# Five changes of order on the engines of a two-layer decoder kernel

### What does this kernel compute?

```python
for i in range(DEPTH):                                   # DEPTH = 2, SEQ = 256, D_MODEL = 1024
    h = x @ w_in[i]
    q_g, k_g, v_g, r_g, a_g, q_d, k_d, v_d, gate_in = jnp.split(h, SPLIT_POINTS, axis=-1)
    log_a = log_sigmoid(a_g @ w_alpha_up[i] + b_alpha[i]) / GLA_TAU
    o = gla_chunked(q_g, k_g, v_g, log_a)                # 4 chunks of 64 tokens, a state between them
    o = rms_norm(o) * gla_norm[i]
    y_gla = (o * silu(r_g)) @ w_gla_o[i]
    y_att = dilated_branch(q_d, k_d, v_d, positions) @ w_att_o[i]      # rotary, 3 head groups
    g_gla, g_att = jnp.split(sigmoid(gate_in), N_BRANCH, axis=-1)
    mix = (g_gla * y_gla + g_att * y_att) @ w_out[i]
    x = layer_norm(DN_ALPHA * x + mix, ln1_g[i], ln1_b[i])
    y_moe = grouped_moe(x, w_router, b_router, w_e_gate[i], w_e_up[i], w_e_down[i])   # 16 experts, top 2
    x = layer_norm(DN_ALPHA * x + y_moe, ln2_g[i], ln2_b[i])
```

### What was edited?

Five things are moved. (1) The conversions of chunks 9 to 14 are done in halves of the contraction dimension, one half after each raw tile, and no longer whole after each second one. (2) VectorE makes the low part of chunk 22 after the low part of the attention output, and that of chunk 23 in two halves, after the first attention branch and after the last part of mix. (3) TensorE waits for the first state (`upd01`) ahead of the o tiles, and for the last one (`upd21`) ahead of the third. (4) In the second layer the second k tile is computed after the gate input `a`. (5) In each norm the first half of the row is centred and multiplied by the gain before VectorE waits for ScalarE's square root.

```diff
--- before.py
+++ after.py
@@ -216,11 +216,11 @@
     + [("an1", 2), ("yg0", 1), ("yg1", 1), ("yg2", 1), ("at0", 1), ("at1", 1), ("yg3", 1)]
     + [("ya0", 2), ("ya1", 2), ("mix0", 1), ("ya2", 2), ("mix1", 1), ("ya3", 2)]
     + [("mix2", 1), ("mix3", 1)]
-    + [s for t in range(TT) for s in ((f"mo0{t}", 2), (f"mo1{t}", 2), (f"ln1a{t}", 2), (f"ln1r{t}", 1),
-                                      (f"ln1n{t}0", 2), (f"ln1n{t}1", 2))]
+    + [s for t in range(TT) for s in ((f"mo0{t}", 2), (f"mo1{t}", 2), (f"ln1a{t}", 2), (f"ln1m{t}", 1), (f"ln1r{t}", 1),
+                                      (f"ln1n{t}0", 1), (f"ln1n{t}1", 2))]
     + [("x1T11", 1), ("part1", 1), ("logits", 2), ("order", 4), ("rated", 2), ("groups", 3), ("sel", 2), ("comb", 3),
        ("rank", 1), ("passes", 4)]
-    + [("ln2a", 3), ("ln2r", 1)] + [(f"ln2n{t}{c}", 2) for t in range(TT) for c in range(2)])
+    + [("ln2a", 3), ("ln2m", 1), ("ln2r", 1)] + [(f"ln2n{t}{c}", 2 if t or c else 1) for t in range(TT) for c in range(2)])
 
 
 
@@ -235,7 +235,8 @@
 PRODUCTS = ((0, 0), (0, 1), (1, 0))
 
 
-HIGH_HALVES, LOW_HALVES = (1, 18, 19, 20), (1, 17, 18, 19, 20)
+HIGH_HALVES = (1,) + tuple(range(9, 15)) + (18, 19, 20)
+LOW_HALVES = (1,) + tuple(range(9, 15)) + (17, 18, 19, 20, 23)
 
 
 def first_halves(which, layer, c):
@@ -752,13 +753,16 @@
                 pe.wait_ge(dve_done, D("x_lo"))
                 arrived(1)
                 ended("k0", two_tiles(6, parts(1), 0, xT))
-                ended("k1", two_tiles(7, parts(1), 1, xT))
+                if layer == 0:
+                    ended("k1", two_tiles(7, parts(1), 1, xT))
                 pe.wait_ge(dve_done, D("wa"))
                 for k in range(KT):
                     for n, (wi, xi) in enumerate(PRODUCTS):
                         mm = pe.matmul(bank[0:RANK, 2, 0:TOK], w_a16[:, wi, k, :], xT[:, k, xi, :],
                                        start=(k == 0 and n == 0), stop=(k == KT - 1 and n == 2))
                 ended("a", mm)
+                if layer:
+                    ended("k1", two_tiles(7, parts(1), 1, xT))
                 pe.wait_ge(small_landed, (layer + 1) * SMALL)
                 pe.wait_ge(act_done, A("aT"))
                 decay_inputs(0)
@@ -802,9 +806,11 @@
                         ended(f"upd{c}{j}", mm)
 
 
-                pe.wait_ge(dve_done, D("upd21"))
+                pe.wait_ge(dve_done, D("upd01"))
                 for b in range(4):
                     t = b // 2
+                    if b == 2:
+                        pe.wait_ge(dve_done, D("upd21"))
                     for i in range(2):
                         h, cols = 2 * (b % 2) + i, slice(i * DV, (i + 1) * DV)
                         values = v_g[:, t, h * DV:(h + 1) * DV]
@@ -1220,8 +1226,10 @@
                     for to, of in ((0, 1), (1, 0), (2, 3), (3, 2)):
                         act.activation(turned[to * 32:(to + 1) * 32, i % 2, :, :],
                                        halves(i % 2)[of * 32:(of + 1) * 32], ACT.Copy, scale=UNSCALE).then_inc(act_done, 1)
-                    if i % 2 == 1:
-                        high(9 + i // 2)
+                    if i:
+                        high_half(9 + (i - 1) // 2, (i - 1) % 2)
+                    if i == 11:
+                        high_half(14, 1)
                     if i == 3:
 
                         act.wait_ge(dve_done, D("oT3"))
@@ -1484,8 +1492,10 @@
                     V.tensor_tensor(dst, dst, rtmp, ALU.add).then_inc(dve_done, 1)
                     if i == 0:
                         low(dve, before, 8)
-                    if i % 2 == 1:
-                        low(dve, before, 9 + i // 2)
+                    if i:
+                        low_half(dve, layer, 9 + (i - 1) // 2, (i - 1) % 2)
+                    if i == 11:
+                        low_half(dve, layer, 14, 1)
                     if i == 1:
 
                         dve.wait_ge(act_done, A("r3"))
@@ -1560,8 +1570,7 @@
                             dve.wait_ge(act_done, A(f"at{qt}"))
                             av = att16[:, :, :, qt * P:(qt + 1) * P]
                             low_part((av[:, :, 0, :], av[:, :, 1, :]), quads(BANK[f"at{qt}"]), 1.0 / X_SCALE)
-                    if j % 2 == 1:
-                        low(dve, before, 22 + j // 2)
+                        low(dve, before, 22)
 
                 def attention_branch(j):
                     dve.wait_ge(*Pn(f"ya{j}"))
@@ -1579,6 +1588,7 @@
                     low_part((mv_[:, :, 0, :], mv_[:, :, 1, :]), mixT[:, 2 * j:2 * j + 2, :], MIX_SCALE)
 
                 attention_branch(0)
+                low_half(dve, layer, 23, 0)
                 attention_branch(1)
                 mix_low(0)
                 attention_branch(2)
@@ -1586,6 +1596,7 @@
                 attention_branch(3)
                 mix_low(2)
                 mix_low(3)
+                low_half(dve, layer, 23, 1)
 
                 dve.wait_ge(act_done, A("alpha_x"))
                 def mixed(c, t):
@@ -1604,16 +1615,24 @@
                     V.bn_aggr(mv[:, t, :], stats[:, t, :, :].rearrange("p c s -> p (c s)")).then_inc(dve_done, 1)
                     own(f"ln1a{t}", 1)
                     V.tensor_scalar(rstd[:, t:t + 1], mv[:, t, 1:2], LN_EPS, None, ALU.add).then_inc(dve_done, 1)
-                    dve.wait_ge(act_done, A(f"ln1{t}"))
-                    V.reciprocal(rstd[:, t:t + 1], rstd[:, t:t + 1]).then_inc(dve_done, 1)
-                    own(f"ln1r{t}")
                     dve.wait_ge(ln1_landed, (layer + 1) * 32)
-                    for c in range(2):
+
+                    def centred(c):
                         cols = slice(c * 512, (c + 1) * 512)
                         xv = x_nat[:, t, cols]
                         V.scalar_tensor_tensor(out=xv, in0=xv, scalar=mv[:, t, 0:1], in1=lnp[:, 0, cols],
                                                op0=ALU.subtract, op1=ALU.mult).then_inc(dve_done, 1)
-                        own(f"ln1n{t}{c}", 1)
+
+                    centred(0)
+                    dve.wait_ge(act_done, A(f"ln1{t}"))
+                    V.reciprocal(rstd[:, t:t + 1], rstd[:, t:t + 1]).then_inc(dve_done, 1)
+                    own(f"ln1r{t}")
+                    for c in range(2):
+                        cols = slice(c * 512, (c + 1) * 512)
+                        xv = x_nat[:, t, cols]
+                        if c:
+                            centred(c)
+                            own(f"ln1n{t}{c}", 1)
                         V.scalar_tensor_tensor(out=xv, in0=xv, scalar=rstd[:, t:t + 1], in1=lnp[:, 1, cols],
                                                op0=ALU.mult, op1=ALU.add).then_inc(dve_done, 1)
 
@@ -1633,18 +1652,25 @@
                         V.bn_aggr(mv[:, t, :], stats[:, t, :, :].rearrange("p c s -> p (c s)")).then_inc(dve_done, 1)
                     own("ln2a", 2)
                     V.tensor_scalar(rstd[:, :], mv[:, :, 1], LN_EPS, None, ALU.add).then_inc(dve_done, 1)
+                    dve.wait_ge(ln2_landed, dve.snap(passes_reg) * 32)
+                    apart(dve)
+
+                    def centred(t, c):
+                        cols = slice(c * 512, (c + 1) * 512)
+                        V.scalar_tensor_tensor(out=x_nat[:, t, cols], in0=bank[:, 2 * t + c, :], scalar=mv[:, t, 0:1],
+                                               in1=lnp[:, 0, cols], op0=ALU.subtract, op1=ALU.mult).then_inc(dve_done, 1)
+
+                    centred(0, 0)
                     dve.wait_ge(act_done, A("ln2"))
                     V.reciprocal(rstd[:, :], rstd[:, :]).then_inc(dve_done, 1)
                     own("ln2r")
-                    dve.wait_ge(ln2_landed, dve.snap(passes_reg) * 32)
-                    apart(dve)
                     for t in range(TT):
                         for c in range(2):
                             cols = slice(c * 512, (c + 1) * 512)
                             xv = x_nat[:, t, cols]
-                            V.scalar_tensor_tensor(out=xv, in0=bank[:, 2 * t + c, :], scalar=mv[:, t, 0:1],
-                                                   in1=lnp[:, 0, cols], op0=ALU.subtract, op1=ALU.mult).then_inc(dve_done, 1)
-                            own(f"ln2n{t}{c}", 1)
+                            if t or c:
+                                centred(t, c)
+                                own(f"ln2n{t}{c}", 1)
                             V.scalar_tensor_tensor(out=xv, in0=xv, scalar=rstd[:, t:t + 1], in1=lnp[:, 1, cols],
                                                    op0=ALU.mult, op1=ALU.add).then_inc(dve_done, 1)
```

### What does the profiler show before the change?

The page is one execution under the profiler, slowest core; times in us unless marked ns, Lnnn a source line. Parts: engine busy times, 40 slices in busy tenths (PEclk is TensorE's granted clock), DMA queues, the critical chain, the costliest instruction groups (busy, mean ns, idle before and its releaser), DMA issues.

```text
span 1561.5 us, 21410 instructions
## 1 busy us (share of the span) xinstructions
PE 1479.5 (95%) x9304; PEld 819.4 (52%) x9304; DVE 539.2 (35%) x718; ACT 465.4 (30%) x579; POOL 2.2 (0%) x7
## 2 busy tenths in 40 slices
PE   8999999999999989889999999999999999898896
PEld 7678588754334323324377785886544344333332
DVE  3748756640111011011156586657301110110112
ACT  4758656330000000000046696662210000000000
POOL 0000000000000000000000000000000000000000
PEclk9999999999999999999999999999999999999999
DMA  9626644879999999999956256367899999999995
GB/s 324 228 99 216 216 163 162 351 272 421 427 427 428 427 429 427 427 428 428 411 197 220 92 196 216 136 227 293 329 430 427 427 426 427 428 427 426 429 428 235
DMA packets 88830, 512.37 MB, mean 328 GB/s; under 512 B 13296, under 2 KB 13552, under 8 KB 63648
## 3 DMA queue, kind: packets, MB, share of 16 engines
q1 hardware_dynamic: 88160, 508.89, 80.7%
q10 hardware_dynamic: 576, 2.10, 0.3%
HBM read 509.92 MB, written 1.05 MB: 327 GB/s over the span
## 4 chain that ended last, share of the span: by engine, by line
PE 70%; DMA 21%; DVE 3%; ACT 3%; issue 2%; SPq 1%; DVEq 0%; ACTq 0%
PE bank L1033 29%; PE bank L675 18%; DMA ring<-in_w_e_up 10%; PE bank L691 9%; DMA area<-in_w_e_up 7%; PE bank L965 4%; PE bank L635 3%; DMA spare<-in_w_e_up 2%; PE bank L991 1%; PE bank L871 1%; PE bank L736 1%; ACT ring L1126 1%; PE bank L901 1%; SPq L512 1%; DMA ring<-in_w_in 1%
## 5 line engine op out<-in xcount | busy, mean ns | idle before, releaser
L1033 PE MATMUL bank<-ring,area 128*64 128x512 f32 x1952 | 432.7, 595 | 27.0 <-DMA ring<-in_w_e_up 9.9
L1033 PEld LDWEIGHTS bank<-ring,area 128*64 128x64 f32 x1952 | 137.6, 137 | 298.5 <-issue 254.3
L675 PE MATMUL bank<-xT,ring 128*128 128x256 f16 x2496 | 279.2, 273 | 3.8 <-ACT area L1221 2.5
L675 PEld LDWEIGHTS bank<-xT,ring 128*128 128x128 f16 x2496 | 241.8, 98 | 37.0 <-issue 4.4
L455 DVE SCALAR_TENSOR_TENSOR ring<-ring 128x4096 f16<-128x4096 f32 x36 | 159.2, 4423 | 66.0 <-ACT ring L1126 65.9
L1772 DVE TENSOR_TENSOR area<-bank,area 128x512 f32<-128x512 f32 x32 | 22.1, 691 | 460.8 <-PE bank L1033 460.8
L1033 PE MATMUL bank<-area 128*64 128x512 f32 x736 | 164.6, 594 | 12.0 <-DMA area<-in_w_e_down 5.1
L1126 ACT ACTIVATE ring<-ring 128x4096 f16<-128x4096 f32 x38 | 137.3, 3614 | 37.7 <-DMA ring<-in_w_in 25.3
L1754 DVE TENSOR_TENSOR x_nat<-x_nat,bank 128x512 f32<-128x512 f32 x56 | 36.0, 683 | 239.6 <-PE bank L991 239.6
L1033 PEld LDWEIGHTS bank<-area 128*64 128x64 f32 x736 | 52.3, 137 | 115.7 <-issue 97.4
L691 PE MATMUL bank<-ring,xT 128*128 128x512 f16 x480 | 105.8, 383 | 0.3 <-ACT area L1158 0.3
(11 more groups left out here) (195 smaller groups left out, 1082.3 us busy)
## 6 DMA issues: line engine op xcount, KB each, us to landing
ring<-in_w_e_gate SPq DMA_DIRECT2D x40, 2048.0 KB, 31.9
ring<-in_w_e_down SPq DMA_DIRECT2D x40, 2048.0 KB, 32.6
ring<-in_w_e_up SPq DMA_DIRECT2D x40, 2048.0 KB, 30.8
ring<-in_w_in SPq DMA_DIRECT2D x34, 2048.0 KB, 9.0
area<-in_w_e_gate SPq DMA_DIRECT2D x18, 2048.0 KB, 29.7
area<-in_w_e_up SPq DMA_DIRECT2D x14, 2048.0 KB, 23.5
area<-in_w_e_down SPq DMA_DIRECT2D x14, 2048.0 KB, 36.7
spare<-in_w_e_up SPq DMA_DIRECT2D x10, 2048.0 KB, 36.6
```

What stands on the lines that cost most here:

```text
L675: mm = pe.matmul(bank[:, b, half * TOK:(half + 1) * TOK], w[:, wi, k, col:col + P], rhs[:, k, xi, :], start=(k == 0 and n == 0), stop=(k = ...
L1033: mm = pe.matmul(bank[n * SLOTS:(n + 1) * SLOTS, b, :], lhs(k), weights(c, kk)[:, n * 512:(n + 1) * 512], start=(k == 0), stop=(k == KT - 1))
```

### How fast was the old version?

| | before |
|---|---|
| median of 3 runs | 1562.12 us (1561.6 to 1562.75) |
| the profiled execution: its time, its span | 1563.35 us, 1561.5 us |
| PE (TensorE) busy | 1479.5 us, 95% of the span |
| DVE (VectorE) busy | 539.2 us, 35% |
| ACT (ScalarE) busy | 465.4 us, 30% |
| DMA | 512.37 MB, 328 GB/s on average |
| chain that ended last | PE 70%, DMA 21%, DVE 3%, ACT 3%, issue 2% |

### What was expected?

The prediction took TensorE to bound the front of a layer and weight transfers the second half of the experts; its terms summed to 10.0 us less, giving 1552.3 us, range 1550.3 to 1556.0.

### Faster or slower?

The kernel now needs 0.81% less time.

The changed kernel takes 1549.74 us (median of 4 runs, 1549.01 to 1550.73), the kernel before 1561.86 us in the same comparison (4 runs, 1561.49 to 1562.75). The ratio is 0.9919, with a 95% interval of 0.9906 to 0.9932: about 12.1 us faster (10.6 to 14.7 by the interval), where 9.8 were forecast (1552.3, range 1550.3 to 1556.0).

The account below looks back on a forecast made before the run.

Parts of the forecast that it names:

- the low parts of chunks 22 and 23: Ahead of the out projection: attention output no longer behind chunk 22's pass, minus 2.3 us; mix ready before TensorE asks, minus 1.7.
- the norms: In each norm, 0.75 us of centring replaces gaps around the square root: about 0.25 us each, four times, minus 1.0.
- halves for chunks 9 to 14: Raw tiles: ScalarE reaches the fifth about 1.7 us earlier, removing TensorE's 1.3 us wait; minus 2.5 us over two layers.
- the o tiles: First two o tiles need only the first state; their 3.5 us of matmuls cover the chain's rest: minus 1.9 us.
- the k tile: Second layer only: the k tile between the gate input and its use covers 0.6 us of wait.
- the gain reaches the end: Expert weight stream becomes continuous only at TensorE's first expert weights, so time saved in front arrives nearly one for one.
- The prediction's strongest case against itself: Chunk 23's late second half holds out projection and expert prefetch: 2 to 4 us a layer back, possibly 1566 us.

### Why was the prediction right in its direction and too small?

The forecast was 9.8 us, from waits of TensorE that were to vanish; 12.1 us were measured (10.6 to 14.7). The waits that were to go did go, for all five parts, and the gain reached the end. What failed is the size of two terms: the one for the low parts of chunks 22 and 23, which counted TensorE's listed idle as the whole price of a wait (4.0 us forecast, 5.1 measured), and the one for the norms, which took 0.25 us each where about 0.5 came (1.0 forecast, about 2.1 measured). A stage below is the time between two marks in TensorE's timeline, in single profiles of each kernel.

**The main cause** is the order of VectorE's work ahead of the out projection. With the low parts of chunks 22 and 23 moved alone the kernel took 1557.81 us against 1563.08, 5.3 us of the 12.1. In each layer the stage ahead of the out projection became 1.47 us shorter (132.31 to 130.84) and the out projection itself 1.09 (22.06 to 20.97). The pass for chunk 23 (4.4 us, behind 3.6 us of conversion on ScalarE) had stood ahead of the mixing, and the pass for chunk 22 ahead of the attention output's low part. The two moves are one chain: with chunk 23's pass put back and chunk 22's left moved, both stages had their old lengths (132.32 and 22.06 us), as TensorE then only waited 1.31 us longer for mix; with chunk 22's pass put back and chunk 23's left moved, 1.29 us a layer were lost.

**The low parts: 4.0 us forecast, 5.1 measured.** The term added up TensorE's listed idle (2.3 us ahead of the attention branch and 1.7 for mix). In a stream of matmuls of the same kind a removed wait gave more: the stage ahead of the attention branch got 1.29 us longer when a wait of 1.14 came back, and the raw tiles gained 1.42 us for a wait of 1.26. The timeline gives the reason. The 96 matmuls of 128x256 take 10.64 us, so they start 0.109 us apart, but each is listed as 0.273 us long (0.216 and 0.379 us for 128x512). The listed idle begins only when the last one ends, 0.16 us after the next would have started in the stream. The Trainium skill's page "TensorE: Matmul & The Clock Gate", section "Single matmul latency", gives a single bf16 matmul, beside the time for its columns, a constant of about 166 ns at the full clock. The trace agrees, with 0.16 us for f16 here. For a layer it comes out so: three listed waits of 1.13, 0.38 and 0.46 us, 0.16 more for each, 0.18 us at the first matmul of the out projection that the list doesn't show (it started 0.29 us after the one before it, and 0.11 after the change), less 0.08 for the second half of chunk 23. That makes 2.55 us, and 2.56 were measured. At two other waits the listed idle was nearly the gain (0.97 us gave 1.04 at the o tiles, 0.56 gave 0.49 at the k tile), so the 0.16 is not a rule for every wait.

**The norms: 1.0 us forecast, about 2.1 measured.** The step said that 0.75 us of centring replaces gaps of 0.4 to 0.5 us and so saves about 0.25 each. It took the difference of the two, but the gap that is filled is itself the gain: the centring has to be done in either order, and it now runs while VectorE would wait for ScalarE. From the end of the variance's line to the result line it took 1.26 us before and 0.77 after in the first norm, and 1.47 and 0.92 in the second, where a further gap of 0.26 us behind the reciprocal went too. In the first norm VectorE's listed wait was only 0.27 us. The rest came because the centring waits for nothing just ahead of it: it starts 0.08 us before the variance's line ends, and the reciprocal starts 0.08 us before the centring ends. With the centring alone moved, the stages with a norm were 0.48 to 0.69 us shorter, though the total, 1561.59 against 1563.08 us, is not measured finely enough to tell 1.0 from 2.1.

**The other three terms** were near: halves for chunks 9 to 14, 2.5 us forecast and 2.8 by the stages (1.42 a layer, again 0.16 more than the listed wait); the o tiles 1.9 and 2.1 (1.03 a layer); the k tile 0.6 and 0.49. The stages' sum is 5.1 + 2.8 + 2.1 + 0.5 + 2.1, 12.6 us, beside 12.1 timed. Moved alone, the five parts, timed in four kernels, took 5.3, 1.0, 1.5 and 3.2 us off by the medians, 11.0 together. The weak place is the halves: alone they measured only 1.0 us (from 2.0 faster to 0.6 slower) although the trace has the full 1.42 us in each layer, and why is open.

**That the gain reaches the end** although 21% of the chain are weight transfers was right. In the profiles the first expert matmul came 7.45 us earlier in the first layer (1.6 of it is the fall of the clock that only the profile of before has there, and some 0.35 lies ahead of the v chunks, where nothing was changed in the first layer), and the next layer began 8.15 us earlier. The 0.70 us more are those of the norm between, so the experts gave nothing back. In the second layer they took 437.38 us against 436.85; the other changed kernels took 436.78 to 436.99, so this half microsecond is not the price of an earlier start, and what it is stays open. The prediction's strongest case against itself did not come: the late low part of chunk 23 did put off the fetch behind it, from 3.6 us ahead of the out projection's start to 5.2 us behind it, but the next fetch still goes out 5.15 us before the out projection's last matmul ends, as before (1077.67 us after the change, 1091.32 before), and with only this part changed the experts' stages kept their lengths within 0.1 us.

### What carries over to other kernels?

An engine with slack can still hold the one that has none, by the order of its program: look at what stands ahead of the result that the busy engine waits for, and move what is needed later behind it, or cut it in halves. Take back one part of such a move at a time, since in a chain the moves don't add: here the move of chunk 22's pass without that of chunk 23's gave nothing. When a gap is filled with work, measure from the last input of the chain to its first output, not the gaps that a listing shows. And price a wait in a stream of matmuls by the distance of the starts around it, less the usual distance.

### What did the runs show of the hardware?

Matmuls of 128x256 f16 on the full array start 0.109 us apart in a stream and are listed as 0.273 us each, so the listed idle before a matmul is 0.16 us short of the time that the wait cost.

TensorE's granted clock falls from 2.4 to 1.2 GHz for a few microseconds at places that differ from profile to profile. In the profile of before it was 0.51 from 40 to 43 us, behind a wait of 1.5 us for ScalarE, and the 96 matmuls there took 22.47 us and not 20.88. With only the centring moved, the same 96 matmuls of the second layer took 22.33 us, at a clock of 0.50 from 813 to 815 us, behind a wait of 0.55 us. In the kernel with only the halves it fell at 333 us, behind 2 us in which PE was busy 0.74 us, and the stage took 1.6 us more. So two spans of single profiles can differ by 1.6 us or more with no change of the work. The lengths of stages were the finer measure: from the raw tiles to the end of the out projection they agreed to 0.02 us between kernels with the same order there. The experts' stages did not; there the same work differed by up to 0.6 us.
